# A retention and gating block on 8 cores: x in pairs of tiles, merged weight loads, and block 3 and context transposed by DMA

## The chip, the cores and the metric

The kernel runs on all 8 cores of one Trainium2 chip. Each core computes one sample of the batch with a program of its own data; the cores exchange nothing. The metric is the device time of the slowest core in microseconds, the median of several runs.

## The reference

For each sample there are x (2048 tokens of 1024) and ctx (256 tokens of 1024). Cut to what matters here:

```
m = silu(cond) @ w_mod + b_mod            # shift, scale, gate; once for x (c), once for ctx (c_ctx)
hx = rms_norm(x, norm_g) * (1 + sc_x) + sh_x
hc = rms_norm(ctx, norm_g) * (1 + sc_c) + sh_c
q, k, v, z_a, u, v_g, z_b, g_a, g_b = split(hx @ w_in)      # 9 parts of 1024
k_c, v_c = part of hc @ w_in                                # they give the start states
q, k = axial_rope(q), axial_rope(k)       # 4 heads of 256
y_a = group_norm(retention forward + backward, chunks of 128) * silu(z_a)
y_b = gelu(u) * spatial_gating(gelu(v_g)) * silu(z_b)
out = (sigmoid(g_a) * (y_a @ w_a) + sigmoid(g_b) * (y_b @ w_b)) @ w_out
result = rms_norm(x + gate * out, final_norm_g)
```

## The kernel before

The work is five programs, one for each engine queue (PE, ScalarE as ACT, VectorE as DVE, GpSimd as POOL, and SP, which only issues DMAs). Their order is written out by hand, and each program runs strictly in its order. Semaphores join them: an event such as `xb_done[t]` is a count that others wait for.

x is 16 tiles of 128 tokens (tiles 0 to 15), in 4 blocks of 512 tokens; ctx is tiles 16 and 17, called block 4. In the start stage (`sp_start`, `pe_start`, `act_start`, `dve_start`, `pool_start`) each tile goes this way:

- SP loads it into one of 8 buffers `xs` (`sp_x`, line 1601), with rows of 4 KB. Tiles 8 to 11 are issued after modulation piece 5 (a wait on `mod_mm`), the rest between the key transposes.
- ScalarE squares it and makes the factor rstd (`act_stat`, line 804): a square with its sum, Ln, Exp.
- VectorE scales it to bf16, `xb` (`dve_xb`, line 1112, 8 buffers).
- PE transposes it to PSUM: for blocks 0 and 1 `pe_xtk` (line 377) does eight tiles for one of the eight 128-column slices kt; for the rest `pe_xtr` (line 387) does one tile at a time.
- The transposed slice is modulated, x * acol + bcol, and written to `hxT` (or `hcT` for context). `act_hx0` and `dve_hx0` do this for blocks 0 and 1; `act_hx` (line 823) and `dve_hx` (line 1143) for blocks 2, 3 and 4, with ScalarE taking six of eight slices of blocks 2 and 3 and four of context's.

The modulation vectors come from w_mod in 12 pieces `wm` (`pe_mod`, line 409; POOL loads them with a cast from float32 to bf16, `pool_wm`, line 1446). Pieces 0 to 7 give acol and bcol (`dve_ab`, line 1121), one for each slice kt; pieces 8 to 11 give the gate, which is wanted only much later. POOL waits for x tile 5 before it issues pieces 1 to 7 and then head 0's v weights.

`pe_first` (line 424) is the loop over kt: it runs the transposes of the next slice and 6 matmuls, which accumulate k and q of block 0 and k of block 1 of head 0. Then `pe_pair0` (line 440) makes the other q and k of head 0, `pe_v0` (line 461) v, `pe_ctx0` (line 517) k and v of context, and `pe_mod` pieces 8 to 11. PSUM banks 0 to 7 are handed on by hand: the waits in these functions on `rope_mul` and `v_out` are for a bank to be free. VectorE multiplies q and k by the rope table (`dve_rope`, lines 1155 to 1172, four products for a unit of q or k of one block), and POOL adds the products (`pool_rope`, line 1451). SP transposes k by DMA into `kn` (`sp_ktr`, line 1607), two DMAs of 128 x 512 for a block; later `sp_ytr` (line 1616) transposes `ynb`, 128 x 1024 bf16, in one.

After the start, for each head: a backward pass over 16 chunks (`pe_back`, line 576) in which PE alternates state updates (`pe_kvb`, line 560) with the z matmuls (`pe_z`, line 542, matmul at line 555), and a forward pass in which the next head's q, k and v are made (`pe_part`, line 473). Then the gating MLP, the merge and the output matmuls with the final norm. The matmuls that go through the helper `group` all bear its line, 351.

## Time and profile before

| | us |
|---|---|
| median of 3 runs | 847.84 (847.18 to 849.09) |
| the profiled execution, its own time | 847.48 |
| its span on the slowest core, core 6 | 846.4 |
| spans of the 8 cores | 839.9 to 846.4 |
| busy: PE | 787.5 (93%) |
| busy: DVE, ACT, POOL | 441.1, 413.1, 326.7 |
| mean granted clock of core 6 | 0.992 |

All times below are of core 6 of the profiled execution, in us from the start of its span. "Busy" is the time in which an engine worked on an instruction; a matmul's weight load is counted apart (PEld). A timeline row merges neighbours of the same kind: start, duration, engine, line, operation, output tile <- input tiles, shapes and count, and in brackets how long the engine was idle before it and who released it. "Landing" is the time from a DMA's issue to its last semaphore increment. The queue of POOL is `software_dynamic` (q0), that of SP `hardware_dynamic` (q1). PE's busy share is 90% or more from the sixth slice (of 21 us) on.

### The profile page before, as it was taken

The numbers are of one execution on the slowest core, as the hardware profiler recorded it, in microseconds if no ns is written. First come the engines' busy times: TensorE is split into PE (matmuls) and PEld (weight loads), VectorE is DVE, ScalarE is ACT, GpSimd is POOL, SyncE is SP. The second block draws the span as 40 slices with busy tenths as digits, with TensorE's granted clock in tenths as the row PEclk, the third lists the DMA queues.
The fourth block names the chain that finished last, engine by engine and source line by source line (L and its number), as shares of the span: only waits on it lengthen the run. The fifth ranks groups of instructions, "written<-read, shape, count | busy, mean of one in ns | idle before, by whom it ended". The sixth has DMA issues, their size and how long they took to land.

```text
span 846.4 us, 14911 instructions; the slowest of 8 cores (839.9 to 846.4 us)
## 1 busy us (share of the span) xinstructions
PE 787.5 (93%) x4672; PEld 429.8 (51%) x4672; DVE 441.1 (52%) x747; ACT 413.1 (49%) x888; POOL 326.7 (39%) x409
## 2 busy tenths in 40 slices
...
GB/s 168 214 210 181 64 162 27 38 40 99 39 42 36 93 49 36 107 103 43 26 63 140 51 20 82 1 1 50 82 93 50 101 50 50 50 51 1 174 297 225
DMA packets 50220, 72.08 MB, mean 85 GB/s; under 512 B 36448, under 2 KB 36832, under 8 KB 48736
## 3 DMA queue, kind: packets, MB, share of 16 engines
...
q8 instruction: 40, 0.66, 0.3%
...
HBM read 84.00 MB, written 8.39 MB: 109 GB/s over the span
## 4 chain that ended last, share of the span: by engine, by line
PE 84%; DMA 6%; ACT 4%; DVE 2%; issue 2%; POOL 1%; SPq 1%; ACTq 0%; DVEq 0%; POOLq 0%
PE ps L351 57%; PE ps L512 10%; PE ps L652 7%; PE ps L555 5%; DMA sb_wm<-wm 3%; DMA sb_xs<-x 2%; PE ps L617 2%; PE ps L572 1%; PE ps L759 1%; ACT sb_junk L809 1%; DVE sb_rtmp L1168 1%; POOL sb_q L1459 1%; DVE sb_rtmp L1167 0%; ACT sb_hxT L835 0%; ACT sb_hxT L820 0%
## 5 line engine op out<-in xcount | busy, mean ns | idle before, releaser
L351 PE MATMUL ps<-sb_hxT,sb_w4s 128*128 128x512 bf16 x512 | 115.7, 379 | 0.1
L1411 DVE TENSOR_TENSOR sb_sga<-ps,sb_sga 128x512 f32<-128x512 f32 x32 | 22.1, 692 | 174.9 <-ACT sb_sgb L1079 174.9
L1078 ACT ACTIVATE sb_sga<-ps 128x512 f32<-128x512 f32 x32 | 19.1, 597 | 178.2 <-PE ps L351 178.2
L1589 POOL TENSOR_TENSOR sb_mT<-sb_sga,sb_sgb 128x512 bf16<-128x512 f32 x32 | 40.4, 1263 | 155.0 <-DVE sb_sgb L1412 155.0
L512 PE MATMUL ps<-sb_hxT,sb_wh 128*128 128x512 bf16 x384 | 89.7, 379 | 0.0
L351 PEld LDWEIGHTS ps<-sb_hxT,sb_w4s 128*128 128x128 bf16 x512 | 50.0, 98 | 60.4 <-issue 0.2
L1473 POOL TENSOR_TENSOR sb_qfb<-sb_q,sb_qdec 128x256 bf16<-128x256 bf16 x64 | 42.9, 670 | 85.9 <-DVE sb_kS L1206 64.6
L1459 POOL TENSOR_TENSOR sb_k<-sb_rtmp 128x512 bf16<-128x512 f32 x32 | 41.3, 1310 | 80.6 <-DVE sb_rtmp L1168 80.6
L555 PE MATMUL ps<-sb_hxT,sb_wh 128*128 128x512 bf16 x256 | 65.9, 386 | 0.0
L351 PE MATMUL ps<-sb_hxT,sb_wZ 128*128 128x512 bf16 x256 | 60.4, 379 | 1.1 <-ACT sb_szb L1069 0.3
L351 PE MATMUL ps<-sb_yaT,sb_w4s 128*128 128x512 bf16 x256 | 60.5, 379 | 0.0
L351 PE MATMUL ps<-sb_wh,sb_hxT 128*128 128x256 bf16 x512 | 60.3, 273 | 0.0
L1230 DVE SCALAR_TENSOR_TENSOR sb_S<-sb_S,sb_gC,ps 128x512 f32<-128x512 f32 x60 | 44.6, 743 | 26.8 <-PE ps L617 25.9
L652 PE MATMUL ps<-sb_hxT,sb_wU 128*128 128x512 bf16 x256 | 58.5, 379 | 0.0
L512 PEld LDWEIGHTS ps<-sb_hxT,sb_wh 128*128 128x128 bf16 x384 | 37.6, 98 | 36.4
L351 PE MATMUL ps<-sb_wV,sb_hxT 128*128 128x512 bf16 x256 | 55.6, 379 | 0.0
L1217 DVE SCALAR_TENSOR_TENSOR sb_S<-sb_S,sb_gC,ps 128x512 f32<-128x512 f32 x60 | 44.8, 747 | 20.3 <-PE ps L572 14.5
L351 PE MATMUL ps<-sb_woutb,sb_mT 128*128 128x512 bf16 x256 | 55.4, 379 | 0.0
L351 PEld LDWEIGHTS ps<-sb_wh,sb_hxT 128*128 128x128 bf16 x512 | 50.0, 98 | 8.5
L1167 DVE TENSOR_TENSOR sb_rtmp<-ps,sb_rope 128x512 f32<-128x512 f32 x64 | 43.7, 683 | 18.4 <-PE ps L351 14.3
L891 ACT ACTIVATE sb_Tb<-sb_S 128x512 bf16<-128x512 f32 x64 | 39.5, 628 | 18.0 <-DVE sb_S L1196 10.6
L914 ACT ACTIVATE sb_Sf<-sb_S 128x512 bf16<-128x512 f32 x64 | 39.9, 624 | 11.7 <-DVE sb_S L1230 11.6
...
## 6 DMA issues: line engine op xcount, KB each, us to landing
sb_xs<-x SPq DMA_DIRECT2D x32, 512.0 KB, 7.5
sb_wh<-wh POOLq DMA_DIRECT2D x16, 512.0 KB, 8.5
sb_w4s<-w POOLq DMA_DIRECT2D x8, 1024.0 KB, 8.2
y<-sb_xs SPq DMA_DIRECT2D x15, 512.0 KB, 4.0
sb_wm<-wm POOLq DMA_DIRECT2D x12, 512.0 KB, 17.5
sb_wst<-wout SPq DMA_DIRECT2D x8, 512.0 KB, 4.1
...
```

Of the source, the lines that this page charges most:

```text
L351: last = pe.matmul(out, l, r, start=(i == 0), stop=(i == len(pairs) - 1))
L512: last = pe.matmul(ps[bank][:], wh[:, w, kt, half * 128:(half + 1) * 128], hxT[:, kt, b * 512:(b + 1) * 512], start=(kt == 0), stop=(kt == 7))
L555: last = pe.matmul(ps[z_bank(h, zn)][:], wh[:, 3, kt, dt * 128:(dt + 1) * 128], hxT[:, kt, tb * 512:(tb + 1) * 512], start=(kt == 0), stop ...
L652: last = pe.matmul(ps[n % 4][:], wU[:, kt, g * 128:(g + 1) * 128], hxT[:, kt, tb * 512:(tb + 1) * 512], start=(kt == 0), stop=(kt == 7))
L891: act.activation(out=Tb[:, c, :, :], in_=S32[:, 1, cur, :, :], func=AF.Copy).then_inc(tb_done.sem, 1)
L914: act.activation(out=Sf[c % 2][:], in_=S32[:, 0, c % 2, :, :], func=AF.Copy).then_inc(sf_done.sem, 1)
L1167: dve.tensor_tensor(out=rt[:, 0, :], in0=ps[bank][:], in1=(cs, sn)[f], op=ALU.mult)
L1217: dve.scalar_tensor_tensor(out=S32[:, 1, 1 - cur, :, :], in0=S32[:, 1, cur, :, :], scalar=gC[:, 4 + h:5 + h], in1=ps[6 + (c + 1) % 2][:].r ...
L1230: dve.scalar_tensor_tensor(out=S32[:, 0, 1 - cur, :, :], in0=S32[:, 0, cur, :, :], scalar=gC[:, h:h + 1], in1=ps[6][:].rearrange("p (a b) ...
L1459: pool.tensor_tensor(out=dst[:, f, :], in0=rt[:, 0, :], in1=rt[:, 1, :], op=(ALU.subtract, ALU.add)[f]).then_inc(rope_add.sem, 1)
L1473: pool.tensor_tensor(out=qfb[c % 3][:, 0, :, :], in0=q, in1=qdec[:, h, 0, :].unsqueeze(1).broadcast_to([128, 2, 128]), op=ALU.mult)
L1589: pool.tensor_tensor(out=mT[:, dtile, tb * 512:(tb + 1) * 512], in0=sga[n % 2][:], in1=sgb[n % 2][:], op=ALU.add).then_inc(m_done.sem, 1)
```

## The change

- x and ctx are laid out on the host in pairs of tiles, and loaded a pair at a time: 9 loads of 1 MB with rows of 8 KB, into 4 buffers. After modulation piece 5, SP issues all five remaining pairs in a row.
- The modulation weights are laid out in 6 pairs. Seven loads: pieces 0 and 1, 2 and 3, 4 and 5, 6, 7, 8 and 9, 10 and 11. The q and k weights of each head are one load. POOL waits for the pair of tiles 4 and 5 before it issues pieces 2 to 7.
- PE transposes only blocks 0, 1 and 2. Block 2 is done in two halves of four slices, with all four tiles at once. Blocks 3 and context are transposed by DMA from `xb` into `xT` (6 DMAs of 128 x 1024), and VectorE alone modulates them, from SBUF.
- In `act_start` the rope table stands ahead of the first tile, and the statistics of tiles 12 to 17 and the modulation of block 2 are interleaved anew. In `dve_start` the order of rope products, xb and masks is new; in `pool_start` head 0's z weights come earlier. `rope_units` has k of blocks 0 and 1 ahead of their q.
- Modulation pieces 8 to 11 move from the end of the start stage into the backward pass of head 0, after chunks 10, 9, 7 and 6.
- PSUM banks of head 0 are assigned anew, and the waits follow them.

The diff, cut to its core (left out: the renamed buffers' other uses, the banks, `dve_xb`, `act_stat`, the reads of x in the last stage, which keep rows of 4 KB, and the host's layout):

```diff
-    x_d = dram_in("x", [N, D])
-    ctx_d = dram_in("ctx", [NCTX, D])
+    x_d = dram_in("x", [NT // 2, 128, 2, D])
+    ctx_d = dram_in("ctx", [128, 2, D])
     cT_d = dram_in("cT", [128, 8, 2])
-    wm_d = dram_in("wm", [12, 128, 2, 8, 128])
+    wm_d = dram_in("wm", [6, 128, 2, 2, 8, 128])
...
-    wm = [m.take(f"wm{i}", [128, 2, 8, 128], BF16) for i in range(4, 8)]
+    wm = [m.take(f"wm{i}", [128, 2, 2, 8, 128], BF16) for i in range(2, 4)]
     m = Cursor(nc, tb_at)
-    wm = [m.take(f"wm{i}", [128, 2, 8, 128], BF16) for i in range(4)] + wm
+    wm = [m.take(f"wm{i}", [128, 2, 2, 8, 128], BF16) for i in range(2)] + wm
+    m = Cursor(nc, ya_at + 8192)
+    wm = wm + [m.take(f"wm{i}", [128, 2, 2, 8, 128], BF16) for i in range(4, 6)]
+
+    m = Cursor(nc, tb_at)
+    xT = {b: m.take(f"xT{b}", [128, 8, 512 if b == 3 else 256], BF16) for b in (3, 4)}
...
-    hx_dve = {0: (0, 2, 4, 6), 2: (0, 1), 3: (0, 1), 4: (0, 1, 4, 5)}
+    hx_dve = {0: (0, 2, 4, 6), 2: (4, 5), 3: tuple(range(8)), 4: tuple(range(8))}
...
+    wm_load = [0, 0, 1, 1, 2, 2, 3, 4, 5, 5, 6, 6]
+    d_wm = [ev(f"d_wm{i}", [0], 16) for i in range(7)]
+
+    d_wh = {s: ev(f"d_wh{s}", heads, 16) for s in ("qk", 2, 3)}
     d_rope = ev("d_rope", [0], 16)
+    d_xT = {b: ev(f"d_xT{b}", range(4 if b == 3 else 2), 16) for b in (3, 4)}
...
+    def pe_hx(pe, b, p):
+
+        on_dve = [kt for kt in range(4 * p, 4 * p + 4) if kt in hx_dve[b]]
+        if on_dve:
+            pe.wait_ge(hxd_done.sem, hxd_done[b, on_dve[-1]])
+        if len(on_dve) < 4:
+            pe.wait_ge(hxa_done.sem, hxa_done[b, 4 * p + 3])
+
+    def pe_xtr(pe, p):
+
+        if p == 0:
+            for t in range(8, 12):
+                pe.wait_ge(xb_done.sem, xb_done[t])
+            pe.wait_ge(rope_mul.sem, rope_mul[0, 1, "k", 1])
+        else:
+            pe_hx(pe, 2, 0)
+        for kt in range(4 * p, 4 * p + 4):
+            bank, at = xtr_bank(kt)
+            for i, t in enumerate(range(8, 12)):
+                last = pe.transpose(psb(bank)[:, at + i * 128:at + (i + 1) * 128],
+                                    xb[t % 8][:, kt * 128:(kt + 1) * 128], ident[:])
         last.then_inc(xtr_done.sem, 1)
 
...
-        if (b, s) == (1, "q"):
-            pe.wait_ge(ab_done.sem, ab_done[7])
-        elif b == 2:
-            pe.wait_ge(v_out.sem, v_out[0, 0 if s == "k" else 1, 1])
-        elif s == "k":
-            pe.wait_ge(rope_mul.sem, rope_mul[0, 2, "q", 1])
-        else:
-            pe.wait_ge(v_out.sem, v_out[0, 2, 1])
-        if s == "k":
-            pe.wait_ge(hxd_done.sem, hxd_done[b, 1])
-            pe.wait_ge(hxa_done.sem, hxa_done[b, 7])
-        for half in range(2):
-            last = group(pe, ps[bank + half][:],
-                         [(wh[:, w, kt, half * 128:(half + 1) * 128], hxT[:, kt, b * 512:(b + 1) * 512])
-                          for kt in range(8)])
+        for i in range(2):
+            if s == "k":
+                pe_hx(pe, b, i)
+            for half in range(2):
+                if i == 0:
+                    if (b, s) == (1, "q"):
+                        pe.wait_ge(ab_done.sem, ab_done[7])
+                    elif s == "q":
+                        pe.wait_ge(v_out.sem, v_out[0, b - 1, half])
+                    else:
+                        pe.wait_ge(rope_mul.sem, rope_mul[0, 2 * (b - 2), "q", 1])
+                for kt in range(4 * i, 4 * i + 4):
+                    last = pe.matmul(ps[bank + half][:], wh[:, w, kt, half * 128:(half + 1) * 128],
+                                     hxT[:, kt, b * 512:(b + 1) * 512], start=(kt == 0), stop=(kt == 7))
         last.then_inc(qk_mm.sem, 1)
...
-
-        pe.wait_ge(rope_mul.sem, rope_mul[0, 0, "q", 1] if b == 1 else rope_mul[0, b, "k", 1])
+    def pe_v0(pe, b, halves=range(2)):
+
         if b == 0:
             pe.wait_ge(d_wh[2].sem, d_wh[2][0])
-        for j in range(2):
+        for j in halves:
+            if b == 1:
+                pe.wait_ge(v_out.sem, v_out[0, 0, j])
+            elif j == 0:
+                pe.wait_ge(rope_mul.sem, rope_mul[0, b, "k", 1])
             for i in range(2):
                 t = 4 * b + 2 * j + i
...
+            if h == 0 and c in (10, 9, 7, 6):
+                pe_mod(pe, {10: 8, 9: 9, 7: 10, 6: 11}[c])
...
             pe_first(pe, kt)
         pe_pair0(pe, 1, "q")
         pe_v0(pe, 0)
+        pe_xtr(pe, 0)
         pe_v0(pe, 1)
-        for t in range(8, 12):
-            pe_xtr(pe, t)
+        pe_xtr(pe, 1)
         pe_pair0(pe, 2, "k")
         pe_pair0(pe, 2, "q")
-        for t in range(12, 16):
-            pe_xtr(pe, t)
         pe_v0(pe, 2)
         pe_pair0(pe, 3, "k")
         pe_pair0(pe, 3, "q")
-        for t in range(16, 18):
-            pe_xtr(pe, t)
         pe_v0(pe, 3)
         pe_ctx0(pe, 0)
         pe_ctx0(pe, 1)
-        for j in range(8, 12):
-            pe_mod(pe, j)
...
     def act_start(act):
         act.wait_ge(d_cT.sem, d_cT[0])
         act.activation(out=sc[:], in_=cT[:], func=AF.Silu).then_inc(sc_done.sem, 1)
+        for b in blocks:
+            act_rope(act, b)
         act.wait_ge(ss_set.sem, ss_set[0])
         for t in range(8):
             act_stat(act, t)
         act_hx0(act, 1)
         act_lg(act)
-        for b in blocks:
-            act_rope(act, b)
-            if b > 0:
-                act_hx0(act, 2 * b + 1)
-            act_decays(act, b)
+        act_decays(act, 0)
+        act_hx0(act, 3)
+        act_decays(act, 1)
+        act_hx0(act, 5)
+        act_decays(act, 2)
+        act_hx0(act, 7)
+        act_decays(act, 3)
         for t in range(8, 12):
             act_stat(act, t)
         act_v(act, 0, 0, 0)
         act_v(act, 0, 0, 1)
+        act_stat(act, 12)
+        act_hx(act, 0)
         act_v(act, 0, 1, 0)
         act_v(act, 0, 1, 1)
-        act_hx(act, 2)
-        for t in range(12, 16):
+        act_hx(act, 1)
+        for t in range(13, 18):
             act_stat(act, t)
-        act_hx(act, 3)
         act_v(act, 0, 2, 0)
         act_v(act, 0, 2, 1)
-        for t in range(16, 18):
-            act_stat(act, t)
...
-    def dve_hx(dve, b):
-        dve.wait_ge(xtr_done.sem, xtr_done[4 * b + 3 if b < 4 else NTC - 1])
+    def dve_hx2(dve):
+
+        dve.wait_ge(xtr_done.sem, xtr_done[2, 1])
+        for kt in hx_dve[2]:
+            bank, at = xtr_bank(kt)
+            dve.tensor_scalar(out=hxT[:, kt, 1024:1536], in0=psb(bank)[:, at:at + 512], scalar1=acol[:, 0, kt:kt + 1],
+                              scalar2=bcol[:, 0, kt:kt + 1], op0=ALU.mult, op1=ALU.add).then_inc(hxd_done.sem, 1)
+
+    def dve_hxT(dve, b):
+
+        dve.wait_ge(d_xT[b].sem, d_xT[b][3 if b == 3 else 1])
         w = 0 if b < 4 else 1
-        for kt in hx_dve[b]:
-            if b < 4:
-                dst, src = hxT[:, kt, b * 512:(b + 1) * 512], psb(4)[:, kt * 512:(kt + 1) * 512]
-            else:
-                at = (kt % 2 + 2 * (kt // 4)) * 256
-                dst, src = hcT[:, kt, :], psb(4)[:, at:at + 256]
-            dve.tensor_scalar(out=dst, in0=src, scalar1=acol[:, w, kt:kt + 1], scalar2=bcol[:, w, kt:kt + 1],
+        for kt in range(8):
+            dst = hxT[:, kt, 1536:2048] if b == 3 else hcT[:, kt, :]
...
         dve_rope(dve, 0, 0, "k")
+        dve_rope(dve, 0, 1, "k")
+        for t in range(8, 12):
+            dve_xb(dve, t)
         dve_rope(dve, 0, 0, "q")
-        dve_xb(dve, 8)
-        dve_xb(dve, 9)
-        dve_rope(dve, 0, 1, "k")
-        dve_xb(dve, 10)
         dve_rope(dve, 0, 1, "q")
-        dve_xb(dve, 11)
-        dve_hx(dve, 2)
+        dve_hx2(dve)
+        dve_xb(dve, 12)
+        dve_xb(dve, 13)
         dve_rope(dve, 0, 2, "k")
-        for t in range(12, 16):
-            dve_xb(dve, t)
+        dve_xb(dve, 14)
+        dve_xb(dve, 15)
         dve_rope(dve, 0, 2, "q")
-        dve_hx(dve, 3)
-        dve_rope(dve, 0, 3, "k")
         for t in range(16, 18):
             dve_xb(dve, t)
+        dve_hxT(dve, 3)
+        dve_masks2(dve)
+        dve_rope(dve, 0, 3, "k")
+        dve_hxT(dve, 4)
         dve_rope(dve, 0, 3, "q")
-        dve_hx(dve, 4)
-        for j in range(8, 12):
-            dve_ab(dve, j)
-        dve_masks2(dve)
...
+            if h == 0 and c in (9, 8, 6, 5):
+                dve_ab(dve, {9: 8, 8: 9, 6: 10, 5: 11}[c])
...
     def pool_wh(pool, h, s):
-        pool.dma_start(out=wh[:, s, :, :], in_=wh_d[h, :, s, :, :]).then_inc(d_wh[s].sem, 16)
-
-    def pool_wm(pool, j):
-        if j >= 8:
-            pool.wait_ge(mod_mm.sem, mod_mm[j - 8])
-        pool.dma_start(out=wm[j % 8][:], in_=wm_d[j]).then_inc(d_wm[j % 8].sem, 16)
+        at = slice(0, 2) if s == "qk" else s
+        pool.dma_start(out=wh[:, at], in_=wh_d[h, :, at]).then_inc(d_wh[s].sem, 16)
+
+    def pool_wm(pool, i):
+        pieces = [j for j in range(12) if wm_load[j] == i]
+        if i == 5:
+            pool.wait_ge(xb_done.sem, xb_done[11])
+        elif i == 6:
+            pool.wait_ge(d_xT[4].sem, d_xT[4][1])
+        at = slice(0, 2) if len(pieces) == 2 else pieces[0] % 2
+        pool.dma_start(out=wm[pieces[0] // 2][:, at], in_=wm_d[pieces[0] // 2, :, at]).then_inc(d_wm[i].sem, 16)
 
     def pool_rope(pool, h, b, s):
...
-        pool.wait_ge(d_xs[5].sem, d_xs[5][5])
-        for j in range(1, 8):
-            pool_wm(pool, j)
+        pool.wait_ge(d_xs[2].sem, d_xs[2][2])
+        for i in range(1, 5):
+            pool_wm(pool, i)
         pool_wh(pool, 0, 2)
-        for b in range(2):
-            for s in "kq":
+        for s in "kq":
+            for b in range(2):
                 pool_rope(pool, 0, b, s)
+        pool_wh(pool, 0, 3)
         pool_rope(pool, 0, 2, "k")
         pool_rope(pool, 0, 2, "q")
-        pool_wh(pool, 0, 3)
-        for j in range(8, 12):
-            pool_wm(pool, j)
+        pool_wm(pool, 5)
         pool_rope(pool, 0, 3, "k")
         pool_rope(pool, 0, 3, "q")
+        pool_wm(pool, 6)
...
-        sp.dma_start(out=xs[t % 8][:], in_=src).then_inc(d_xs[t % 8].sem, 16)
+    def sp_x(sp, p):
+
+        if p >= 4:
+            sp.wait_ge(xb_done.sem, xb_done[2 * p - 7])
+        sp.dma_start(out=xs[p % 4][:], in_=x_d[p] if p < 8 else ctx_d).then_inc(d_xs[p % 4].sem, 16)
...
         sp.dma_start(out=cmat[:], in_=cmat_d).then_inc(d_dec.sem, 16)
         sp.dma_start(out=rowA[:], in_=rowA_d.partition_broadcast(128)).then_inc(d_dec.sem, 16)
         sp.wait_ge(mod_mm.sem, mod_mm[5])
-        for t in range(8, 12):
-            sp_x(sp, t)
+        for p in range(4, 9):
+            sp_x(sp, p)
+        sp_xT(sp, 3, range(12, 16))
         sp_ktr(sp, 0, 0)
-        for t in range(12, 16):
-            sp_x(sp, t)
         sp_ktr(sp, 0, 1)
-        for t in range(16, 18):
-            sp_x(sp, t)
+        sp_xT(sp, 4, range(16, 18))
         sp_ktr(sp, 0, 2)
         sp_ktr(sp, 0, 3)
+
+    def sp_xT(sp, b, rows):
+        for i, t in enumerate(rows):
+            sp.wait_ge(xb_done.sem, xb_done[t])
+            sp.dma_start_transpose(out=xT[b][:, :, i * 128:(i + 1) * 128], in_=xb[t % 8][:]).then_inc(d_xT[b].sem, 16)
 
     def sp_forward(sp, h, b):
```

## Rows read from the trace of the kernel before

**Rows 1.** Waits of PE, 0 to 150 us: who was waited for, us in total, times, longest
```profile
PE ps L351 <- DMA sb_wm<-wm: 28.3, 4, 22.4
PE ps L384 <- DVE sb_xb L1118: 9.7, 6, 2.1
```

**Rows 2.** Waits of PE from 150 us to the end
```profile
PE ps L572 <- DVE sb_S L1217: 0.4, 2, 0.2
PE ps L351 <- ACT sb_szb L1069: 0.3, 1, 0.3
```

**Rows 3.** Timeline of PE: start, us, line, tiles, count, idle before and its releaser
```profile
62.05 3.62 PE L351 MATMUL ps<-sb_hxT,sb_wh 128*128 128x512 bf16 x16
...
74.57 1.72 PE L406 MATMUL ps<-sb_ident,sb_xb 128*128 128x128 bf16 x28 [1.69 <-DVE sb_rtmp L1168]
80.66 8.75 PE L351 MATMUL ps<-sb_hxT,sb_wh 128*128 128x512 bf16 x32 [4.36 <-ACT sb_hxT L835]
...
110.30 3.66 PE L351 MATMUL ps<-sb_wh,sb_hcT 128*128 128x256 bf16 x32
...
118.28 0.54 PE L351 MATMUL ps<-sb_sc,sb_wm 128*128 128x2 bf16 x16 [2.21 <-DMA sb_wm<-wm]
118.68 3.45 PE L555 MATMUL ps<-sb_hxT,sb_wh 128*128 128x512 bf16 x8
```

**Rows 4.** Chain that ended last: start, us, x tile 5 and wm piece 1
```profile
5.88 21.05 DMA sb_xs<-x
...
27.47 9.65 DMA sb_wm<-wm
```

**Rows 5.** DMAs issued from 31.3 to 32.3 us: KB written, us to landing
```profile
sb_wm<-wm POOLq DMA_DIRECT2D x1, 512.0 KB, 25.5
sb_wh<-wh POOLq DMA_DIRECT2D x1, 512.0 KB, 29.1
```

**Rows 6.** Timeline of the DMA issues of SP
```profile
53.01 2.04 SPq L1605 DMA_DIRECT2D sb_xs<-x  x4
```

**Rows 7.** Timeline of ACT, 65 to 125 us
```profile
76.39 4.12 ACT L835 ACTIVATE sb_hxT<-ps,sb_bcol,sb_acol 128x512 bf16<-128x512 bf16 x6 [3.04 <-PE ps L406]
...
82.08 1.06 ACT L809 ACTIVATE sb_junk<-sb_xs 128x1024 bf16<-128x1024 f32 x1
...
83.76 1.06 ACT L809 ACTIVATE sb_junk<-sb_xs 128x1024 bf16<-128x1024 f32 x1
```

**Rows 8.** Timeline of DVE, 60 to 125 us
```profile
62.07 0.68 DVE L1168 TENSOR_TENSOR sb_rtmp<-ps,sb_rope 128x512 f32<-128x512 f32 x1
...
66.25 2.62 DVE L1118 TENSOR_SCALAR sb_xb<-sb_xs,sb_rstd 128x1024 bf16<-128x1024 f32 x2
...
76.40 1.00 DVE L1152 TENSOR_SCALAR sb_hxT<-ps,sb_acol,sb_bcol 128x512 bf16<-128x512 bf16 x2 [1.22 <-PE ps L406]
```

**Rows 9.** Timeline of POOL: two rope additions
```profile
70.21 2.96 POOL L1459 TENSOR_TENSOR sb_k<-sb_rtmp 128x512 bf16<-128x512 f32 x2 [1.89 <-DVE sb_rtmp L1168]
```

**Rows 10.** Tile kn: the scaling that reads it, ns, and its transposes' us to landing
```profile
L1206 DVE TENSOR_SCALAR sb_kS<-sb_kn,sb_kdec x16: 468/480/502, 121.5 to 366.6; 128x1024 bf16<-128x1024 bf16 x16
...
DMA to landing us min/median/max: 2.3/2.4/14.1
```

**Rows 11.** Tile yT: issue ns min/median/max of its transposes, and us to landing
```profile
L1622 SPq DMA_TRANSPOSE sb_yT<-sb_ynb x16: 1232/1234/2469, 157.6 to 432.2; - x16
...
DMA to landing us min/median/max: 2.8/3.0/10.1
```

**Rows 12.** Queues from 110 to 112 us: packets, MB, share
```profile
q0 software_dynamic: 78, 0.31, 95.7%
q1 hardware_dynamic: 43, 0.01, 4.2%
```

**Rows 13.** Queue of SP from 116 to 118 us
```profile
q1 hardware_dynamic: 724, 0.18, 115.2%
```

**Rows 14.** One load of w4s, issued at 623.6 us
```profile
sb_w4s<-w POOLq DMA_DIRECT2D x1, 1024.0 KB, 8.1
```

More of the change, by code:

```diff
@@ L139, in build @@
     m = Cursor(nc, ya_at)
-    xs = [m.take(f"xs{i}", [128, D], F32) for i in range(4)]
+    xs = [m.take(f"xs{i}", [128, 2, D], F32) for i in range(2)]
     xb = [m.take(f"xb{i}", [128, D], BF16) for i in range(4)]
@@ L240, in build @@
     d_ident = ev("d_ident", [0], 16)
-    d_xs = [ev(f"d_xs{i}", [t for t in tiles if t % 8 == i], 16) for i in range(8)]
-    d_wm = [ev(f"d_wm{i}", [j for j in range(12) if j % 8 == i], 16) for i in range(8)]
-    d_wh = [ev(f"d_wh{s}", heads, 16) for s in range(4)]
+    d_xs = [ev(f"d_xs{i}", [p for p in range(9) if p % 4 == i], 16) for i in range(4)]
+    wm_load = [0, 0, 1, 1, 2, 2, 3, 4, 5, 5, 6, 6]
+    d_wm = [ev(f"d_wm{i}", [0], 16) for i in range(7)]
+    d_wh = {s: ev(f"d_wh{s}", heads, 16) for s in ("qk", 2, 3)}
     d_rope = ev("d_rope", [0], 16)
+    d_xT = {b: ev(f"d_xT{b}", range(4 if b == 3 else 2), 16) for b in (3, 4)}
     d_kn = [ev(f"d_kn{b}", heads, 32) for b in blocks]
@@ L267, in build @@
     xtk_done = ev("xtk_done", range(8))
-    xtr_done = ev("xtr_done", range(8, NTC))
+    xtr_done = ev("xtr_done", [(2, p) for p in range(2)])
     rope_set = ev("rope_set", blocks)
@@ L420, in pe_mod @@
             last = group(pe, out[:, 2 * half:2 * half + 2],
-                         [(wm[j % 8][:, half, kin, :], sc[:, kin, :]) for kin in range(8)])
+                         [(wm[j // 2][:, j % 2, half, kin, :], sc[:, kin, :]) for kin in range(8)])
         last.then_inc(mod_mm.sem, 1)
@@ L431, in pe_first @@
             w = 1 if s == "k" else 0
[L432 to L433 removed]
+            if kt == 0 and b == 0 and s == "k":
+                pe.wait_ge(d_wh["qk"].sem, d_wh["qk"][0])
             for half in range(2):
```

121 lines of the change are left out of this document (44 added, 77 removed).

## The prediction

> **What bounds the kernel now.** I read the waits of PE first, in two stretches. Up to 150 us PE waits for the modulation weights (28.3 us) and for the normed rows xb (9.7 us), and for some smaller things [rows 1]. From 150 us to the end it waits 0.7 us in all [rows 2]. So the kernel is a start of about 118 us with holes in it, and then some 728 us in which PE is the bound. The change touches almost only the start, so its worth is how much sooner PE comes to the first z matmul (line 555), which begins at 118.68 us [rows 3].
>
> Then I read PE's timeline. Three points divide the start: the last matmul of `pe_first` ends and the group of 16 begins at 62.05 (I call this T1); blocks 2 and 3 and context follow; z begins at 118.68. From T1 to z are 56.6 us, of which I count 41.0 as work: 16 matmuls of 512 columns take 3.46 us (3.62 with the tail of the last), 32 of 256 columns take 3.5 (3.66), 28 transposes 1.72, so 55 to 60 ns each, and one modulation piece about 0.45 (0.54) [rows 3]. That is 5 query/key groups (17.3), 4 v groups and one context group (17.5), 80 transposes (4.4), 4 pieces (1.8). The rest is holes, among them 1.69 us for the rope products ahead of the transposes of block 2, 4.36 us for ScalarE's modulation of block 2 and 2.21 us for the last modulation weights; and the first 8 z matmuls take 3.45 us, half pace, where 8 take 1.73 elsewhere [rows 3].
>
> **Part 1, up to T1: no gain taken.** Ahead of tile 5 the two queues now carry 1 MB more of source (pieces 0 and 1 of wm are one load). Tile 5 landed at 26.9 and wm piece 1, the first issued after it, at 37.1 [rows 4]. Piece 7, issued at about 30.9, landed 25.5 later, at 56.4, and head 0's v weights, issued at about 31.4, landed 29.1 later, at 60.5 [rows 5]. That is 6 pieces in 19.3 us, 3.2 us for each (1 MB of source). So the x pairs land about 3 us later, the first transposes begin 4 to 5 us later (a pair of tiles is there only when both are), and PE's wait for piece 1 is replaced by a wait for xb. What hides this: PE cannot pass piece 7 anyway, and the bytes ahead of piece 7 are the same as before. ScalarE no longer has the rope table between its modulations in that loop; it stands ahead of tile 0, where ScalarE waits for x anyway. Against it stands a new collision: SP waits for piece 5 as before (its x issues began at 53.0 [rows 6]), but then issues four pairs, 4 MB, instead of 2 MB, in 8 KB packets where piece 7 and v have 4 KB ones, so these two get about half of the DMA engines instead of two thirds. I put piece 7 at 57.8 and v at 64. Then mod, xtk, ScalarE's modulation and the last six matmuls (0.45 + 0.45 + 1.4 + 1.4, with hand-overs 3.9) make T1 = 61.7, and v is in time for 65.5. I take T1 as unchanged, 62.0; bounds 59.5 (no collision, PE's own loop) and 65.
>
> **Part 2, blocks 2 and 3.** ScalarE's prices: a tile statistic every 1.68 us, a 512-wide modulation 0.66 (6 in 4.12) [rows 7]. VectorE's: a rope product 0.6, so 2.4 us for a unit; two xb beside POOL's additions 2.62 (one elsewhere I put at 0.8, an estimate under that); a modulation from PSUM 0.5 [rows 8]. POOL's two additions of a unit take 2.5 to 2.96 [rows 9].
> PE: q of block 1 to 65.5, v of block 0 to 69.0. It then waits for xb of tile 11; the last of these x pairs lands at 66 as tile 11 did, its statistic ends at 69.5 and its xb at 70.4. Sixteen transposes 0.9 (71.3), v of block 1 3.5 (74.8). ScalarE in the meantime does two v copies, statistic 12 and four modulations: 75.0. Second sixteen transposes: 75.9. These hide most of the old 4.36 us wait. Key and query of block 2: 7.0 (82.9); v 3.5 (86.4).
> VectorE then sets the end. ScalarE's v copies, two modulations and statistic 13 end at 79.1, so xb 13 ends at 79.9; rope k2 82.3; xb 14 and 15 beside POOL 84.9; rope q2 87.3; xb 16 and 17 89.9. Behind them stands the new modulation of block 3, eight tensor_scalar of 512 from SBUF. No row has it; the nearest is the scaling of kn, 1024 wide, bf16, SBUF to SBUF, 480 ns [rows 10]; from above the 0.5 of PSUM [rows 8]. I take 0.3 each, as 480 ns for twice the width is nearest: four ready at 91.1, eight at 92.3 (bounds 90.9 and 93.9). PE stands from 86.4 to 91.1, **4.7 us**: this is the new wait. Taken away in exchange are 48 transposes on PE (2.6) and the old holes around them.
> The transposes by DMA: yT has the same 128 x 1024 shape, 1.23 us to issue and 3.0 to land, 10.1 at worst [rows 11]. Tile 15's is issued at 85.0 and lands near 88.5, so I cost it at nothing, covered by VectorE's xb 16 and 17. Queued behind these four on SP are the key transposes of blocks 0 and 1 (4 x 1.23, 4.9 us of issue), whose reader comes long after.
> PE: key and query of block 3, 91.1 + 7.0 = 98.1; v 101.6. VectorE: masks 2.4 (94.7), rope k3 97.1.
>
> **Part 3, context.** xT of context is issued at 91.2 and 92.5, to 93.7. Here POOL's load of wm pieces 8 and 9 is in flight: it is issued after q2's additions, near 90, and carries 2 MB of source, 6.4 us, until about 98. What a transposing DMA suffers beside such a load is in the trace: kn took 2.4 us in the median and 14.1 at worst [rows 10]; between 110 and 112 us the load's queue moved 78 packets and the transposes 43 [rows 12], and when the load had drained, 724 in 2 us [rows 13]. So packets alternate about one to one, and a transpose of 1024 packets stands until the load is through: both land near 99.9 (bounds 96.7 without the load, 107 with 14.1 from the last issue). VectorE: eight of 256 wide, 0.2 each, 101.5; rope q3 103.9. Context's matmuls wait for that (2.3 us) and end at 107.4. z begins at **107.4 instead of 118.7: 11.3 us**.
> The Trainium skill (DMA: Bandwidth & Descriptors, section on queues, rings and completion order) says that an engine drains a whole packet of some 9 to 17 descriptors from one ring before it turns to the next. By that rule the context transposes would pass the load and land near 97; here [rows 12] speak against it, and the sum goes by the rows.
>
> **Part 4, after z begins.** The four modulation pieces move into the backward pass of head 0, in PE's order, where PE is the bound: 4 x 0.45 = 1.8 us. Their last weights are issued after q3's additions, near 106.5, and are wanted at piece 10, some 14 us after z begins, about 121; 2 MB of source take 8 to 10 us. Cover if late: none, since PE goes in order. Head 1's weights are queued behind them on POOL, wanted at about 127. The merged load of query and key of later heads has 18 us of cover. The x reads of the last stage keep their 4 KB rows. I cost these at nothing.
>
> **Larger packets** themselves I cost at nothing. A load of 1024 KB, 8 KB to a partition, landed alone in 8.1 us [rows 14], 4.05 for each 512 KB, where the start's queued loads of 512 KB already come every 3.2 us [rows 5]. What a doubled load saves is a fixed part that the queue hides. I allow 1 us to either side, which lies inside T1's bounds.
>
> **Sum.** -11.3 + 1.8 = -9.5 us. The profiled execution took 847.48 us (span 846.4 and 1.1 around it), 0.36 under the median of the runs shown. 847.48 - 9.5 = 838.0; against the median, 838.3.
>
> **Rivals.**
> A. The transposes pass the loads, as kn's median of 2.4 would have it [rows 10]: context lands at 97, rope q3 ends at 101.5, v of block 3 hides it, z at 105.2: 836. If T1 also comes at 60, 834. For it: the median landing. Against: [rows 12]. 0.15. (The Trainium skill's rule, named in part 3, would give this case.)
> B. The transposes come late: they stand behind weights longer than I take, as kn did. Context at 107 instead of 99.9 gives 845.4; block 3's last at 95.5 instead of 88.5, with its eight modulations, gives 843. For it: the 14.1 of [rows 10]. Against: there four loads were queued, here one. 0.2.
> C. The other side: the x loads of SP go ahead of POOL's in the collision near 54 us. Piece 7 then waits for up to 4 MB, 4 x 3.2 = 12.8 us, T1 moves to about 74, and everything after it by 12: 850. It decides from T1 = 71.5 on. Against: before, x tiles and v weights shared, and v landed first. 0.05.
> D. The change does not do what it says: PE's new wait for VectorE (4.7) grows to the 10 us gained, because xb beside POOL is slower than 1.3 us each. Price 847.5, no change. 0.03.
>
> **Numbers.** My forecast has 0.57. Its own range, from the bounds of T1 (-2.5, +3) and of the modulation (-0.2, +1.6), is 836 to 842. To hold 8 in 10 the range takes in most of A and of B: 833.8 to 844.5. A measurement here tells about 0.2%, 1.7 us, from no change. Faster by more: all but C, D and the worst of B, 0.92; within: 0.03; slower: 0.05.
>
> **What would show it.** In the profile after: T1 at 60 to 63; PE waits once for xb 11 (about 1.5), once for VectorE's modulation of block 3 (4 to 5) and once for rope q3 ahead of context (about 2); z at 106 to 109; no wait for wm in the backward pass; four line-351 groups of 128x2 between the z groups. The prediction is wrong if T1 moves by over 3 us, if a DMA transpose is what PE or VectorE waits for by more than 3 us, or if the part after z grows by over 2.5 us.

## The result and the profile after

After the change the kernel takes 844.05 us (median of 5 runs) against 848.0 before, a ratio of 0.9952 (95% interval 0.9936 to 0.9967): about 4.0 us faster, where I forecast 9.5. In some executions the cores of a die ran at a lower granted clock (one of these five); the ratios here and below leave those out. Lines below are of core 0, the slowest of the profiled execution with a span of 843.0, where no other core is named.

PE's waits up to 130 us (who was waited for, us in total, times, longest) answer to [rows 1]:

```profile
PE ps L361 <- DMA sb_wm<-wm: 27.7, 2, 26.6
PE ps L392 <- DVE sb_xb L1121: 9.9, 6, 2.3
PE ps L465 <- DVE sb_hxT L1160: 4.8, 1, 4.8
PE ps L414 <- DVE sb_xb L1121: 4.7, 1, 4.7
PE ps L361 <- DVE sb_rtmp L1176: 3.5, 1, 3.5
```

The wait for the modulation of block 3 (4.8) is the one that I had put at 4.7. The one for xb of tile 11 was to be 1.5, and the one ahead of context 2.3. PE's timeline (start, us, idle before) answers to [rows 3]:

```profile
58.94 3.62 PE L465 MATMUL ps<-sb_hxT,sb_wh 128*128 128x512 bf16 x16
62.39 3.66 PE L361 MATMUL ps<-sb_wh,sb_hxT 128*128 128x256 bf16 x32
70.72 1.86 PE L414 MATMUL ps<-sb_ident,sb_xb 128*128 128x128 bf16 x16 [4.67 <-DVE sb_xb L1121]
72.38 4.23 PE L361 MATMUL ps<-sb_wh,sb_hxT 128*128 128x256 bf16 x32
76.45 1.06 PE L414 MATMUL ps<-sb_ident,sb_xb 128*128 128x128 bf16 x16
77.34 7.20 PE L465 MATMUL ps<-sb_hxT,sb_wh 128*128 128x512 bf16 x32
84.38 3.66 PE L361 MATMUL ps<-sb_wh,sb_hxT 128*128 128x256 bf16 x32
92.84 9.33 PE L465 MATMUL ps<-sb_hxT,sb_wh 128*128 128x512 bf16 x32 [4.80 <-DVE sb_hxT L1160]
102.00 3.66 PE L361 MATMUL ps<-sb_wh,sb_hxT 128*128 128x256 bf16 x32
109.14 6.26 PE L361 MATMUL ps<-sb_wh,sb_hcT 128*128 128x256 bf16 x32 [3.48 <-DVE sb_rtmp L1176]
115.23 1.89 PE L566 MATMUL ps<-sb_hxT,sb_wh 128*128 128x512 bf16 x8
```

Read it in pairs. The same 32 matmuls take 7.20 for block 2 and 9.33 for block 3; the same 32 of 256 columns take 3.66 for v and 6.26 for context. Each slow group stands behind a pause of PE. z begins at 115.23, not 107.4. The windows of that stretch (PE, PEld, DVE, ACT, POOL busy, granted clock, DMA share, GB/s) show the clock:

```profile
76.00:88.00 12.00, 12.00 (x86) 7.37 (x84) 8.80 (x13) 9.95 (x24) 4.43 (x5) 1.00 0.60 115
88.00:98.00 10.00, 5.20 (x15) 1.95 (x15) 8.18 (x21) 0.60 (x1) 3.41 (x3) 0.66 0.74 132
98.00:105.00 7.00, 7.00 (x48) 4.45 (x47) 3.25 (x7) 0.60 (x1) 2.49 (x2) 1.00 1.13 173
105.00:116.00 11.00, 7.52 (x43) 5.22 (x41) 5.68 (x12) 2.21 (x6) 3.25 (x4) 0.69 0.53 92
```

A mean of 0.66 over 10 us means half speed for 6.8 of them (0.34 x 10 / 0.5), 1.2 GHz instead of 2.4: a part of the pause, and then some 4.5 us of the matmuls behind it. The page TensorE: Matmul & The Clock Gate of the Trainium skill (Part 1) says that the clock has these two levels and none between; the paces here agree, 3.45 us for 8 matmuls of 512 columns [rows 3] at half against 1.89 above. Before the change there was such a pair too: behind a wait of 4.36 us block 2 took 8.75 [rows 3], and block 3, behind 0.87, took 7.07 (core 6 of before):

```profile
97.50 7.07 PE L351 MATMUL ps<-sb_hxT,sb_wh 128*128 128x512 bf16 x32 [0.87 <-ACT sb_hxT L835]
```

Why context was late stands in three views. First the tile xT: line 1658 is the issue of its six transposes (ns min/median/max), the last line the time to landing.

```profile
L1160 DVE TENSOR_SCALAR sb_hxT<-sb_xT,sb_acol,sb_bcol x8: 400/402/404, 91.2 to 93.5; 128x512 bf16<-128x512 bf16 x8
...
L1658 SPq DMA_TRANSPOSE sb_xT<-sb_xb x6: 1231/1280/3838, 79.3 to 98.2; - x6
DMA to landing us min/median/max: 2.7/3.2/8.9
```

Then the timelines of SP, POOL and VectorE:

```profile
87.85 6.36 SPq L1625 DMA_TRANSPOSE sb_kn<-sb_k  x4
94.30 7.73 SPq L1658 DMA_TRANSPOSE sb_xT<-sb_xb  x2
```

```profile
90.69 0.72 POOL L1462 DMA_DIRECT2D sb_wm<-wm  x1
```

```profile
91.21 2.66 DVE L1160 TENSOR_SCALAR sb_hxT<-sb_xT,sb_acol,sb_bcol 128x512 bf16<-128x512 bf16 x8
...
104.24 2.14 DVE L1160 TENSOR_SCALAR sb_hcT<-sb_xT,sb_acol,sb_bcol 128x256 bf16<-128x256 bf16 x8 [2.87 <-DMA sb_xT<-sb_xb]
```

And the queues from 94 to 96, from 96 to 98 and from 102 to 104 us (packets, MB, share), which answer to [rows 12, 13]:

```profile
q0 software_dynamic: 33, 0.27, 76.0%
q1 hardware_dynamic: 4, 0.00, 0.3%
```

```profile
q0 software_dynamic: 43, 0.35, 97.7%
q1 hardware_dynamic: 36, 0.00, 2.7%
```

```profile
q1 hardware_dynamic: 2148, 0.53, 126.1%
```

POOL's load of wm pieces 8 and 9 is issued at 90.69 and lands 11.2 us later, at 101.9. From 94 to 98 us SP's queue moves 4 and 36 packets in 2 us; once the load is through, 2148. SP itself is held: one of its issues takes 3.84 us instead of 1.23. The second transpose of context, issued at 98.2, has landed at 104.1.

### The profile page after: what moved, and what is told of

Same layout as the page of the kernel before. It is cut to its first block, busy times and chain, and to the rows that moved or that the text cites. A ratio compares the mean times of both kernels' runs of the same rounds, so it can differ in the third digit from the quotient of the medians.

```text
span 843.0 us, 14790 instructions; the slowest of 8 cores (836.9 to 843.0 us)
## 1 busy us (share of the span) xinstructions
PE 783.7 (93%) x4624; PEld 427.3 (51%) x4624; DVE 442.7 (53%) x757; ACT 407.8 (48%) x878; POOL 320.3 (38%) x400
## 4 chain that ended last, share of the span: by engine, by line
PE 85%; DMA 7%; ACT 2%; DVE 2%; SPq 2%; issue 1%; ACTq 0%; DVEq 0%; POOL 0%; POOLq 0%
PE ps L361 59%; PE ps L523 10%; PE ps L664 7%; DMA sb_xs<-x 5%; PE ps L566 5%; DMA sb_wm<-wm 2%; PE ps L630 2%; PE ps L583 1%; PE ps L465 1%; PE ps L765 1%; SPq L1625 1%; DMA sb_xT<-sb_xb 1%; SPq L1658 1%; ACT sb_junk L815 1%; ACT sb_Tb L892 0%
## 5 line engine op out<-in xcount | busy, mean ns | idle before, releaser
L1238 DVE SCALAR_TENSOR_TENSOR sb_S<-sb_S,sb_gC,ps 128x512 f32<-128x512 f32 x60 | 44.6, 744 | 25.7 <-PE ps L630 24.8
L1225 DVE SCALAR_TENSOR_TENSOR sb_S<-sb_S,sb_gC,ps 128x512 f32<-128x512 f32 x60 | 44.9, 748 | 21.6 <-PE ps L583 12.2
L1472 POOL TENSOR_TENSOR sb_q<-sb_rtmp 128x512 bf16<-128x512 f32 x32 | 40.7, 1292 | 16.8 <-DVE sb_rtmp L1176 16.8
## 6 DMA issues: line engine op xcount, KB each, us to landing
sb_xs<-x SPq DMA_DIRECT2D x8, 1024.0 KB, 16.6
```

The source lines that it names most:

```text
L1225: dve.scalar_tensor_tensor(out=S32[:, 1, 1 - cur, :, :], in0=S32[:, 1, cur, :, :], scalar=gC[:, 4 + h:5 + h], in1=ps[6 + (c + 1) % 2][:].r ...
L1238: dve.scalar_tensor_tensor(out=S32[:, 0, 1 - cur, :, :], in0=S32[:, 0, cur, :, :], scalar=gC[:, h:h + 1], in1=ps[6][:].rearrange("p (a b) ...
L1472: pool.tensor_tensor(out=dst[:, f, :], in0=rt[:, 0, :], in1=rt[:, 1, :], op=(ALU.subtract, ALU.add)[f]).then_inc(rope_add.sem, 1)
```

## The experiments

The table gives means over the eight cores, each read from PE's timeline of that core: T1, the first matmul of block 3 and how long its 32 take, how long context's 32 take, the start of z, and the rest of the span from z on.

| kernel | T1 | block 3 at | takes | context takes | z | block 3 to z | rest | ratio to before (interval) |
|---|---|---|---|---|---|---|---|---|
| before | 60.39 | 96.30 | 7.02 | 3.66 | 115.96 | 19.7 | 727.6 | 1 |
| after | 59.05 | 91.66 | 9.30 | 5.71 | 113.44 | 21.8 | 727.7 | 0.9952 (0.9936, 0.9967) |
| e1_wm5_late | 61.09 | 92.79 | 9.44 | 3.65 | 110.82 | 18.0 | 729.7 | 0.9932 (0.9899, 0.9966) |
| e2_xT4_first | 61.01 | 93.02 | 9.36 | 4.38 | 112.47 | 19.5 | 728.4 | 0.9923 (0.9889, 0.9957) |
| e3_hxT3_first | 60.30 | 91.94 | 9.00 | 5.41 | 114.25 | 22.3 | 727.7 | 0.9949 (0.9919, 0.9979) |
| e4_fill | 60.67 | 92.97 | 7.07 | 3.86 | 112.95 | 20.0 | 727.7 | 0.9929 (0.9893, 0.9964) |
| e5_rope_in_loop | 63.94 | 93.61 | 9.28 | 5.23 | 114.96 | 21.3 | 727.6 | 0.9988 (0.9976, 0.9999) |
| e6_wm_single | 59.11 | 91.50 | 9.29 | 5.69 | 113.24 | 21.7 | 727.7 | none, 844.55 us profiled |
| e7_x_at_mod4 | 59.59 | 90.96 | 9.23 | 5.64 | 112.58 | 21.6 | 727.7 | 0.9964 (0.9949, 0.9979) |
| e8_three | 58.55 | 91.29 | 7.07 | 3.66 | 106.90 | 15.6 | 728.9 | 0.9927 (0.9909, 0.9945) |
| e9_ctx_by_pe | 59.08 | 90.36 | 8.54 | 3.65 | 106.98 | 16.6 | 727.7 | 0.9894 (0.9873, 0.9914) |
| e10_wm5_xT4 | 58.97 | 91.18 | 9.51 | 3.65 | 109.26 | 18.1 | 729.3 | 0.9955 (0.9938, 0.9971) |
| e11_three_mod4 | 59.27 | 90.95 | 7.07 | 3.66 | 106.57 | 15.6 | 728.6 | 0.9926 (0.9909, 0.9942) |
| e12_ctx_by_pe_fill | 59.75 | 90.96 | 7.07 | 3.66 | 106.57 | 15.6 | 727.7 | 0.9882 (0.9863, 0.9902) |

On average, then, the change started block 3 4.6 us sooner than before (91.66 against 96.30), and lost 2.1 of them between block 3 and z.

e1 to e4, e5 to e8 and e9 to e12 each shared a chip. Where two kernels share T1's code, T1 still differs by up to 2.5 us; so I compare the time from block 3 to z. By the ratios alone only e9 and e12 (faster) and e5 (slower) stand clear of after; what is said of the others rests on one profiled execution of each.

**Theory.** Context's transposes are held by the load beside them, and PE runs at half pace behind its pauses. **Rivals.** SP's key transposes stand in front; or VectorE sets the end whatever the loads do.

**e1_wm5_late.** The load moves behind block 3's additions.

```
-        pool_wm(pool, 5)
         pool_rope(pool, 0, 3, "k")
         pool_rope(pool, 0, 3, "q")
+        pool_wm(pool, 5)
```

> The changed kernel with POOL's load of modulation pieces 8 and 9 issued after the rope additions of block 3, not before. Theory T (that load holds up the transposes of context, which landed 8.9 and 5.9 us after issue, the last at 104.1): both land within about 3 us of issue, near 97 to 98, VectorE's rope q3 ends near 104 instead of 108.8, PE's wait ahead of context falls from 3.5 us to under 1, z starts 3 to 5 us sooner and the time is 840 to 841.5. Rival C (half pace of PE after its pauses is what cost the time, whatever the transposes do): z starts at most 2 us sooner, 842.5 to 844. Rival S (SP's own issue order is the limit): the last transpose is still issued after 98 and lands after 101, under 2 us gained.

On core 0, tile xT, and two of PE's waits:

```profile
DMA to landing us min/median/max: 2.7/3.4/4.5
```

```profile
PE ps L523 <- DMA sb_wh<-wh: 2.1, 1, 2.1
PE ps L361 <- DMA sb_wm<-wm: 0.6, 1, 0.6
```

Without the load beside them the transposes land in 4.5 us at most (6.5 on the worst core; 8.4 to 9.8 over the cores of after), and context runs at full pace. But now wm pieces 8 to 11 and head 1's weights come late in the backward pass, and the rest after z grows by 2.0 us on average: of the 3.8 gained from block 3 to z half is given back. The time cannot be told from after's.

**e2_xT4_first.** `sp_xT(sp, 4, ...)` ahead of the key transposes of blocks 0 and 1.

> The changed kernel with SP issuing the two transposes of context before the four key transposes of blocks 0 and 1. Rival S (SP's order is the limit): they are issued at about 89.9 and 91.6, land by 95, z starts 4 us sooner, 840 to 841.5. Theory T (the load of pieces 8 and 9, in flight from 92.5 to 101, blocks what is not through by then): the first gets through, the second, waiting for the xb of tile 17 at 91.2, is caught and lands near 100 to 102; rope q3 2 to 4 us sooner, z 1 to 3 us sooner, 841.5 to 843.

From block 3 to z 2.4 us less, where e1 took off 3.8; the worst landing on its slowest core was still 11.8 us. The place on SP counts too, but less than the load.

**e3_hxT3_first.** `dve_hxT(3)` ahead of `dve_xb` of tiles 16 and 17.

> The changed kernel with VectorE's modulation of block 3 ahead of the scaling of tiles 16 and 17. The theory that VectorE's order sets the start of block 3: the modulation starts at 89.3 (the last transpose of block 3 lands at 89.2) instead of 91.2, PE's key matmuls of block 3 start 1 to 2 us sooner. Since context still comes through the blocked transposes, z gains only what the half pace of PE gives back: 0 to 2 us, time 842.5 to 844. If instead the transposes of block 3 were the limit, nothing moves at 92.8. If context's transposes come later, as tiles 16 and 17 are scaled later, the time rises by up to 1 us.

The pause before block 3 shrank from 4.9 to 3.7 us on average, but from block 3 to z it took 0.5 more: context's rows are made later and meet the same load, and the pause ahead of context grew from 3.4 to 4.5. No gain in all.

**e4_fill.** Matmuls whose result nobody reads (bank 6), 21 ahead of block 3's keys and 22 ahead of context.

```
+        pe_fill(pe, 21)
         pe_pair0(pe, 3, "k")
...
+        pe_fill(pe, 22)
         pe_ctx0(pe, 0)
```

> The changed kernel with 21 matmuls of 512 columns, whose result nobody reads, put on PE ahead of block 3's key matmuls and 22 ahead of context's, where PE paused 4.8 and 3.5 us. Theory C (the granted clock falls to half after such a pause, and the matmuls behind it run at half pace): the granted clock stays near full from 88 to 98 and from 105 to 116 us, block 3's 32 matmuls take 7.0 to 7.2 us instead of 9.3 and context's 32 take 3.66 instead of 6.3, z starts 3 to 5 us sooner, 839.5 to 841.5. Rival: the half pace comes with the time or with the DMA traffic and not with the pause: the same 9.3 and 6.3 us, and the time is unchanged or up to 1 us longer for the added matmuls.

PE's timeline on core 0:

```profile
90.46 4.70 PE L672 MATMUL ps<-sb_hxT,sb_wh 128*128 128x512 bf16 x21
95.43 7.07 PE L465 MATMUL ps<-sb_hxT,sb_wh 128*128 128x512 bf16 x32 [0.28 <-DVE sb_hxT L1167]
102.34 3.66 PE L361 MATMUL ps<-sb_wh,sb_hxT 128*128 128x256 bf16 x32
105.83 4.91 PE L672 MATMUL ps<-sb_hxT,sb_wh 128*128 128x512 bf16 x22
111.44 3.65 PE L361 MATMUL ps<-sb_wh,sb_hcT 128*128 128x256 bf16 x32 [0.70 <-DVE sb_rtmp L1183]
```

Block 3 takes 7.07 on all cores: the half pace comes from the pause, and costs 2.2 us there. Yet the way from block 3 to z shrank by 1.8 us only, and not by the 4 that the two groups give (2.2 and 1.9), since context's rows were not there before: PE, done earlier, waited longer. The gain is that of context's own matmuls. Nor does every pause cost: on core 3 of e5 context ran at full pace (3.65) behind 3.69 us, on core 5 of e4 at 5.32 behind 1.97.

**e5_rope_in_loop.** ScalarE's `act_rope` goes back between its modulations.

> ScalarE's rope table goes back between its modulations of blocks 0 and 1, where it stood before the change; all else is as after. Theory (the table's place is what lets PE reach the group of 16 three us sooner): that group begins near 61 to 62 instead of 58.9, PE waits again about 1.3 us in its loop for ScalarE's modulation (hxT, line 826), and, since the wait for xb 11 then shrinks by as much, z begins at about the same time: kernel within 1 us of after. Rival (the larger weight loads did it, the table did nothing): the group of 16 stays at 58.5 to 59.5.

T1 63.94 instead of 59.05, z 1.5 us later. The table's place is worth 4.9 us at T1. Of these 1.9 stand again as a longer wait for xb 11 (3.5 in after, 1.58 in e5), about 1.0 goes with the pace behind it, and a third remains: more than I expected. By the ratios e5 is 3 us slower than after. Against before's 60.39, e5's T1 is 3.5 us later, more than the 2.5 by which T1 varies: the rest of the change costs time there, and the table's new place pays for it.

**e6_wm_single.** Pieces 0 to 7 of wm loaded one by one (ten loads instead of seven).

> Pieces 0 to 7 of wm are loaded one by one (512 KB, 4 KB to a partition) as before the change, the last four still in two pairs. Theory (larger packets are worth little): PE's first long wait for wm ends 1 to 2 us sooner (26.6 to about 25), since piece 0 need not wait for piece 1, later waits of 1 to 2 us come back, and the group of 16 begins at 58 to 60; kernel within 1 us of after. Rival (larger packets speed the loading): the group of 16 begins at 61.5 or later and the x pairs of tiles 8 and 9 land after 64.

On core 7 PE's first wait for wm ended after 22.3 us instead of 25.7, but it then waited 4.8 us for xb of the third tile; T1 and z as after. The larger loads of wm did nothing at T1, in either direction.

**e7_x_at_mod4.** `sp.wait_ge(mod_mm.sem, mod_mm[4])` instead of `[5]`.

> SP waits for the modulation matmuls of piece 4 instead of piece 5 before it issues the five x pairs of tiles 8 to 17. Theory (what was gained at the group of 16 is lost to the x pairs, which set xb 11): the pair of tiles 8 and 9 is issued near 49 instead of 51.5 and lands near 60.5, PE's wait for xb 11 goes from 4.7 to about 2.5 us, all up to block 3's keys comes 2 us sooner (91 instead of 92.8), and z about 1.5 us sooner where the context rows allow it: 842.5. Rival (ScalarE and VectorE set the end, not the loads): wait for xb 11 above 4, z unchanged. Second rival: piece 7 or the v weights land later for it, the group of 16 moves to 61 or more and the kernel is as after.

The wait for xb 11 fell from 3.5 to 2.7 us on average and z by 0.9; too little to be told by the time.

**e8_three.** e1, e2 and fillers (18 and 8) together.

> Three edits together: wm pieces 8 and 9 loaded after the rope additions of block 3, context rows transposed ahead of the key transposes, and 18 and 8 filler matmuls ahead of block 3's keys and of context, which write a bank nobody reads. Theory (two separate causes, the transposes' traffic and the half-pace clock, add): block 3's 32 matmuls take 7.1 instead of 9.3, context's rows have landed by 101, context's matmuls take 3.7, z begins at 108 to 110 on most cores and the kernel takes 839.5 to 841. Rival (one chain of VectorE sets the end whatever the loads do: 16 rope products, xb and modulations): z at 110.5 or later, 842 to 844.

z at 106.90, 6.5 us sooner than after; 1.2 of them went after z, to weights that come late.

**e9_ctx_by_pe.** Context goes back to PE; block 3 stays with DMA. The 16 transposes stand in the pause before block 3.

```
         pe_v0(pe, 2)
+        pe_xtc(pe)
         pe_pair0(pe, 3, "k")
...
-        sp_xT(sp, 4, range(16, 18))
```

> The context rows alone go back to PE: 16 transposes into banks 4 and 5 in the pause ahead of block 3's keys, VectorE modulates from PSUM, no DMA transpose for context. Theory (context's transposing DMAs, held up beside POOL's load, cost what my sum lacked there): VectorE no longer waits 2.9 us for them, the rope of block 3 ends 2 to 3 us sooner, PE's pause ahead of context falls from 3.5 to 1 or less, z begins near 111.5 on core 0, and the kernel is 1.5 to 2.5 us faster than after. Rival (VectorE is busy anyway and reads PSUM at 0.5 us for each piece): z within 0.7 us of after's.

PE's timeline on its slowest core, 2:

```profile
88.09 0.61 PE L425 MATMUL ps<-sb_ident,sb_xb 128*128 128x128 bf16 x8 [1.73 <-DVE sb_xb L1132]
89.76 1.01 PE L425 MATMUL ps<-sb_ident,sb_xb 128*128 128x128 bf16 x8 [1.07 <-DVE sb_xb L1132]
91.54 8.95 PE L475 MATMUL ps<-sb_hxT,sb_wh 128*128 128x512 bf16 x31 [0.76 <-DVE sb_hxT L1175]
100.33 3.66 PE L361 MATMUL ps<-sb_wh,sb_hxT 128*128 128x256 bf16 x32
105.01 3.65 PE L361 MATMUL ps<-sb_wh,sb_hcT 128*128 128x256 bf16 x32 [1.02 <-DVE sb_rtmp L1191]
108.71 1.67 PE L576 MATMUL ps<-sb_hxT,sb_wh 128*128 128x512 bf16 x7
```

The best of the plain versions: 9 us under before, twice the gain of the change as made. From block 3's start to z it takes 16.6 us on average, after takes 21.8. Of the 5.2 between them 2.4 are the pause ahead of context (3.4 to 1.0), 2.1 context's own pace (5.71 to 3.65), 0.8 block 3's (9.30 to 8.54). By the ratios e9 is 4.9 us faster than after, where I had expected 1.5 to 2.5. VectorE's eight slices from PSUM take 2.64 us; from SBUF they took 2.14 in after:

```profile
99.62 2.64 DVE L1175 TENSOR_SCALAR sb_hcT<-ps,sb_acol,sb_bcol 128x256 bf16<-128x256 bf16 x8
```

**e10_wm5_xT4.** The edits of e1 and e2, without the fillers of e8.

> Both edits against the late context transposes and no filler: wm pieces 8 and 9 loaded after block 3's rope additions, and the context transposes ahead of the key transposes. Theory (two causes that add): the context rows land within 4 us of their issue, VectorE does not wait for them, block 3's 32 matmuls still take 9.3 (half pace after a pause of 4.8), z begins on average 3 to 4 us later than in the run of three edits (106.9) and 2 to 3 us sooner than after (113.4). Rival (the fillers gave all of it): z as in after. Second rival (the fillers gave nothing once the loads are moved): z at 107 to 108.

Block 3 to z 18.1 us. The rows land in time, the pause at context is 1.5, but 1.6 us are given back after z (PE waits 1.9 us for wm on core 3). e2's edit on top of e1's took nothing more off this stretch (18.1 against 18.0). Beside e8, which adds only the fillers, it splits the 6.2 us between after and e8: 3.7 for moving the load, 2.5 for the pace. Against e9 it loses 1.5 us up to z, mostly in block 3's pace, and 1.6 behind it, because it moves a load that has a due time.

**e11_three_mod4.** e8 with e7's edit.

> The three edits of e8_three and the x pairs issued one piece sooner, after piece 4's matmuls. Theory (with the late part mended, the wait for xb 11 is next and falls by what the x pairs gain): wait for xb 11 from 4.7 to 2.5 us, z 1 to 2 us sooner than in e8_three on most cores, kernel 839 to 840. Rival (POOL's loads of piece 7 and the v weights give back what x gains): kernel 840.5 to 841.5.

z 106.57 and 106.90, ratio 0.9926 and 0.9927: no difference, where I expected a gain of 1 to 2 us. The wait for xb 11 fell by 0.7 us only.

**e12_ctx_by_pe_fill.** e9 with fillers (18 and 8).

> Context transposed by PE as in e9_ctx_by_pe, with 18 and 8 filler matmuls ahead of block 3's keys and of context; pieces 8 and 9 are loaded where after loads them. Theory (traffic and clock add): block 3 takes 7.1, context 3.7 instead of 6.3, z at 107 to 108.5 on average, kernel 840.5 to 842, about as e8_three and 3 us under e9_ctx_by_pe. Rival (with PE's own transposes in the way and PSUM reads on VectorE, rope of block 3 ends later): z at 109.5 or later, 842.5 or more.

Block 3 takes 7.07, block 3 to z 15.6 us, the rest after z 727.6 to 727.8 on every core. Its ratio, 0.9882, is the lowest, but its interval overlaps e9's, where I had expected 3 us between them; only the trace tells the 1.0 us from block 3 to z.

## Why the prediction was wrong

**The step that failed is part 3**, context, and with it a term that stood in no part and so was put at nothing: PE's pace behind a pause. On core 0 z begins 7.8 us after the forecast, and the steps add up to it: block 3's start +1.7 (92.84 against 91.1), its matmuls and v +2.3 (the end of v, 105.66, is 4.1 behind the 101.6), the start of context +1.2 more (109.14 against 103.9), its matmuls with what follows +2.6. The pace is the larger part: 2.3 and 2.6, and most of the 1.7. The rest after z came 1.7 under the forecast, and 7.8 - 1.7 is the 6 us between 838.0 and 844.05.

*Part 1.* T1 was put at 62.0 and came at 58.94. That compares core 6 of before, one of its two latest, with core 0 of after; on average over the cores T1 went from 60.39 to 59.05. The forecast of no gain was near by luck: I took the later first transposes as hidden and the rope table's move as worth nothing, and e5 shows a loss of about 3.5 us paid for by a gain of 4.9. e6 shows that wm's larger loads, costed at nothing, were worth nothing at T1; those of x and of q and k were not tried apart. PE did not wait for piece 7 on core 0.

*Part 2.* xb of tile 11 was forecast at 70.4 and was ready at 70.5, because it hangs on the x pairs and not on T1. So what T1 gained stands as a wait, 4.7 us instead of 1.5. The transposes and v behind it then ran partly at half pace, 1.86 and 4.23 where the next such groups took 1.06 and 3.66. ScalarE and VectorE work on what these transposes give, so block 3's rows came late too. The pause before block 3 was right (4.7 and 4.80), and so was its cause; both its ends came 1.6 to 1.7 us late. Eight modulations take 2.66 us together, 0.33 each against my 0.3: one alone lasts 0.402, but they overlap. The 32 matmuls after it took 9.33 instead of 7.0. Rows that I had quoted showed the price: block 2's 32 in 8.75 us behind a wait of 4.36, z's first eight in 3.45 behind 2.21 [rows 3]. I counted the first as work at full pace, noted the second and took it for something of before, not for what a pause of 4.7 would bring again.

*Part 3.* I took the time of the transposes from the load's drain, which is the right mechanism: without the load (e1) they land in 4.5 us at most on this core. But I let both be issued at 91.2 and 92.5. SP was held by its own queue: four key transposes took it 6.36 us instead of 4.9 and two of context 7.73 instead of 2.5, so the second was issued at 98.2 and landed at 104.1, not 99.9. By the rule of the Trainium skill (DMA: Bandwidth & Descriptors, on queues, rings and completion order), that an engine drains a whole packet of one ring before it turns to the next, as I read it, the transposes would have passed the load. 4 and 36 packets in 2 us beside it, and 2148 after it, do not agree with that reading. Nor was the exchange one to one: [rows 12] have 78 to 43, and here it was 33 to 4 and then 43 to 36. These are sums over 16 engines; how the packets alternate on one engine was not measured. Then the clock: the pause of 3.48 ahead of context put its 32 matmuls at 6.26 instead of 3.5. On average context by DMA, with both effects, cost 5.2 us (e9). With context on PE the profiled execution took 837.2 us; that this is near my 838.0 is chance, as block 3 still took 8.54.

*Part 4.* No wait for weights came in the backward pass, as forecast. But the rest after z is 727.8 where I had 729.5: the 1.8 us of the four pieces fit, and 1.6 came back because before's z began at half pace (3.45) and after's does not (1.89). That is the same missing term, here in my favour. e1 and e10 show how thin that cover is: a load issued some 20 us later makes PE wait 0.6 to 2.1 us.

*Rivals.* A (the transposes pass) did not come; B came in part, for context: its two times were 843 and 845.4, and the result lies between them, but not by its mechanism alone, as the landing was at 104.1 and not at 107; C did not, T1 fell. D in its words did not: the pause stayed at 4.8. My doubt lay on the landing of a DMA, and I priced it to 845.4; the half pace lay in no case.

**What stays open.** Why one issue of SP is held for 3.84 us is not shown. The longest issue was 3.6 to 5.0 us over the cores of after and 1.3 to 3.0 in e1, without the load beside it. Which part of the change makes T1 later, before the table's move, was not taken apart. What decides whether a pause of 2 to 4 us is followed by half pace stays open. Whether block 3 too would be better on PE was not tried.
